# An encoder layer on eight cores: copies in bf16 of the branch-gate, branch and output weights, written in the first mixer tile and read in the later ones

## The chip, the cores and the metric

The kernel runs as one program on the 8 cores of one Trainium2 chip. Each core has five engines with queues of their own: TensorE (PE, with its weight loads as PEld), VectorE (DVE), ScalarE (ACT), GpSimd (POOL) and SyncE (SP). In this kernel POOL and SP mostly issue DMAs. The metric is device time in microseconds of the slowest core. The sequence is split: core c computes batch c // 2 and half c % 2 of its 4096 tokens, and there is no exchange between cores.

## The reference, cut to what matters

One layer: a half-step SwiGLU feed-forward, a mixer of three branches, and a second half-step feed-forward. The changed weights are `w_branch_gate` (1024 x 3072), the three `w_proj` matrices (512 x 1024 each) and `w_out` (1024 x 1024).

```python
x = x + 0.5 * rmsnorm(swiglu(rmsnorm(x, ffn1_pre), ...), ffn1_post)
h = rmsnorm(x, mix_pre)
q, k, v, gu, gv, qm = jnp.split(h @ w_in, splits, axis=-1)
br_attn = gqa_blocks(q, k, v) @ w_proj_attn
br_gmlp = gmlp_spatial_gate(gelu(gu), gelu(gv), ...) @ w_proj_gmlp
br_mem = memory_cross_attention(qm, km, vm) @ w_proj_mem
gates = jax.nn.sigmoid(h @ w_branch_gate + b_branch_gate).reshape(b, s, 3, D_MODEL)
merged = gates[:, :, 0] * br_attn + gates[:, :, 1] * br_gmlp + gates[:, :, 2] * br_mem
x = x + rmsnorm(merged @ w_out, mix_post)
x = x + 0.5 * rmsnorm(swiglu(rmsnorm(x, ffn2_pre), ...), ffn2_post)
```

## The kernel before, in words

Tokens are handled in tiles of 512 (`TT`). The first feed-forward runs over all 8 tiles of the batch (`NA`), because the keys and values of the whole sequence are needed. The mixer runs over the core's own 4 tiles (`NB`, index `tb`). In mixer tile tb, `project(tb)` makes the projections from `hM`; then `stage(tb)` interleaves the attention groups with other matmul pieces. In tile 0 these pieces are the 24 branch gates (`gates(0, q, ...)`, 8 matmuls each, two pieces per gate). In tiles 1 to 3 they are the second feed-forward of the tile before, `t = NA + tb - 1`. Then `merge(tb)` multiplies by the branch weights (24 chunks q of 4 matmuls, line 561), and for tb above 0 it also makes the gates (24 chunks of 8 matmuls, line 538), four chunks ahead of the branch chunks. `wo(tb)` (line 575) is the output projection, 64 matmuls, and the next tile's `project` (lines 452, 461, 470) follows at once. After the fourth tile the last feed-forward runs alone.

Weights pass through `wun`, a ring of 6 units of 2048 bf16 columns. All of them are float32 in DRAM; POOL's DMA turns them into bf16 on the way. `unit_plan` gives each load its units (`place`) and the matmul chunks that must be over before it may be issued (`unit_before`); POOL issues the loads in this order and waits at each for those chunks. A load of a `bg` (a sixth of the branch gates) or of `wo` takes two units and 1024 KB there, one of `pr` (a sixth of the branch weights) takes one unit and 512 KB. In tiles 1 to 3 the second half of `wo` goes to `AT` instead (line 1583), once the last `down` has read `AT`.

SP issues the activations' transfers in a fixed order. In each mixer tile it reloads the residual (`xr<-x1s`, line 1493, four DMAs of 512 KB; in tiles 1 to 3 each waits until the tile before has stored the same buffer), loads the rotary table `rgain`, waits until gate 23 is over and loads the next tile's normalised input (`hM<-hms`, line 1498, 1024 KB of bf16). Then it waits for the outputs of the tile and stores them (line 1503). `project` of the next tile waits for `hM` through the semaphore `hml`.

Of the kernel before, what the change touches and what calls it, by code (L numbers as in the profile page):

```python
# [8 lines left out]
BF16 = mybir.dt.bfloat16  # L9
# [14 lines left out]
NB = OWN // TT  # L24
# [70 lines left out]
def unit_plan():  # L95

    place, before, now = {}, {}, {}
    turn = 0

    def load(key, n, end):  # L100
        nonlocal turn
        u = turn if turn + n <= NUNIT else 0
        turn = (u + n) % NUNIT
        place[key] = (u, n)
        before[key] = []
        for x in range(u, u + n):
            if now.get(x) is not None and now[x] not in before[key]:
                before[key].append(now[x])
            now[x] = end

    def pair(t, jj):
        last = 1 if t == 0 else t
        load(("wg", t, jj), 1, ("g", last, 2 * jj + 1))
        load(("wu", t, jj), 1, ("u", last, 2 * jj + 1))

    for t in range(NA):
        if t != 1:
            for jj in range(NJ // 2):
                pair(t, jj)
    for tb in range(NB):  # L120
        load(("gv", tb), 2, ("gv", tb, 3))
        load(("qm", tb), 2, ("qm", tb, 3))
        load(("q", tb), 2, ("q", tb, 3))
        if tb == 0:
            load(("bg", tb, 0), 2, ("bg", tb, 3))
            load(("bg", tb, 1), 2, ("bg", tb, 7))
            load(("gm", tb), 2, ("gm", tb, 3))
            for g in range(2, 6):
                load(("bg", tb, g), 2, ("bg", tb, 4 * g + 3))
            for g in range(6):  # L130
                load(("pr", tb, g), 1, ("pr", tb, 4 * g + 3))
        else:
            for jj in range(NJ // 2):
                pair(NA + tb - 1, jj)
                if jj == 1:
                    load(("gm", tb), 2, ("gm", tb, 3))
            load(("bg", tb, 0), 2, ("bg", tb, 3))
            for g in range(6):
                if g < 5:
                    load(("bg", tb, g + 1), 2, ("bg", tb, 4 * g + 7))  # L140
                load(("pr", tb, g), 1, ("pr", tb, 4 * g + 3))
        load(("wo", tb, 0), 2, ("wo", tb, 3))
        if tb == 0:
            load(("wo", tb, 1), 2, ("wo", tb, 3))
    for jj in range(NJ // 2):
        pair(NA + NB - 1, jj)
    return place, before


def build_pass(known):  # L150
    nc = bass.Bass("TRN2", target_bir_lowering=False)
    T = Ticks(known)
# [24 lines left out]
    out = nc.dram_tensor("out", [OWN, D], F32, kind="ExternalOutput").ap()  # L177
    x1s = nc.dram_tensor("x1s", [OWN, D], F32).ap()
    hms = nc.dram_tensor("hms", [NB, 128, 8 * TT], BF16).ap()

    place, unit_before = unit_plan()
    slot = {}

    with ExitStack() as es:
        def sb(name, shape, dt):
            return es.enter_context(nc.sbuf_tensor(name, list(shape), dt))
# [5 lines left out]
        wun = sb("wun", [128, NUNIT, 2048], BF16)  # L192
        hT = sb("hT", [128, 8, TT], BF16)
        hM = sb("hM", [128, 8, TT], BF16)
        AT = sb("AT", [128, NJ, TT], BF16)
# [74 lines left out]
        s = Named()  # L270
# [1112 lines left out]
        def sp(e):  # L1383
# [28 lines left out]
            def load_rope(kind, n, before):  # L1412
                if before is not None:
                    ev = ("kvr", before[1], 1) if before[0] == "k" else ("qr", before[1], 3)
                    e.wait_ge(s[ev[0]], T.at(*ev))
                e.dma_start(out=rgain[:, :, :].rearrange("p b n -> p (b n)"), in_=rope[n]
                            ).then_inc(s["rope"], T.up("rope", kind, n, by=16))
# [10 lines left out]
            for b in range(4):  # L1428
# [4 lines left out]
                        in_=rows_d[:, 4096:4352].partition_broadcast(128)).then_inc(s["gqk"], T.up("gqk", by=16))  # L1433
            load_rope("k", 0, None)
            for t in range(NA):
# [7 lines left out]
                if t == 0:  # L1443
# [3 lines left out]
                                in_=rows_d[:, 3584:4096].partition_broadcast(128)).then_inc(s["bs"], T.up("bs", by=16))  # L1447
# [29 lines left out]
                if t == 1:  # L1477
# [2 lines left out]
            e.dma_start(out=gpost[0][:, :], in_=rows_d[:, 2048:3072].partition_broadcast(128)  # L1480
                        ).then_inc(s["gp0"], T.up("gp0", 1, by=16))
            load_rope("q", 0, ("k", NA - 1))
            for tb in range(NB):
                for b in range(4):
                    r0 = tb * TT + b * 128
                    if tb:
                        e.wait_ge(s[f"ost{b}"], T.at(f"ost{b}", tb - 1))
                    elif b < 2:
                        e.wait_ge(s["htok"], T.at("htok", ("x", NA - 1), b + 2))
                    else:  # L1490
                        e.wait_ge(s["htok"], T.at("htok", ("x1", NA - 1), b))
                    e.wait_ge(s[f"x1st{b}"], T.at(f"x1st{b}", tb))
                    e.dma_start(out=xr[:, b, :], in_=x1s[r0:r0 + 128, :]
                                ).then_inc(s[f"xr{b}"], T.up(f"xr{b}", "b", tb, b, by=16))
                if tb + 1 < NB:
                    load_rope("q", tb + 1, ("q", tb))
                    e.wait_ge(s["bg"], T.at("bg", tb, 23))
                    e.dma_start(out=hM[:, :, :].rearrange("p k n -> p (k n)"), in_=hms[tb + 1]
                                ).then_inc(s["hml"], T.up("hml", tb + 1, by=16))
                for b in range(4):  # L1500
                    e.wait_ge(s["xres"], T.at("xres", "dn", NA + tb, b))
                    r0 = tb * TT + b * 128
                    e.dma_start(out=out[r0:r0 + 128, :], in_=xr[:, b, :]
                                ).then_inc(s[f"ost{b}"], T.up(f"ost{b}", tb, by=16))
# [4 lines left out]
        def pool(e):  # L1509
            def load(key, src):  # L1510
                for ev in unit_before[key]:
                    e.wait_ge(s[ev[0]], T.at(*ev))
                u, n = place[key]
                e.dma_start(out=wun[:, u:u + n, :].rearrange("p a n -> p (a n)"), in_=src  # L1514
                            ).then_inc(s[f"w{u}"], T.up(f"w{u}", key, by=16))

            def load_wd(which, j, n):
                e.dma_start(out=wd[:, j:j + n, :].rearrange("p j n -> p (j n)"), in_=wdn[which][:, j * D:(j + n) * D]
                            ).then_inc(s["wd"], T.up("wd", which, j, by=16))

            def load_pair(t, which, jj):
                load(("wg", t, jj), wg[which][jj])
                load(("wu", t, jj), wu[which][jj])
# [10 lines left out]
            fp32 = {"gv": w_gv, "qm": w_qm, "q": w_q, "gm": w_gu, "bg": w_bg, "pr": w_pr, "wo": w_out}  # L1534
# [22 lines left out]
            for tb in range(NB):  # L1557
                load(("gv", tb), fp32["gv"][0])
                load(("qm", tb), fp32["qm"][0])
                load(("q", tb), fp32["q"][0])  # L1560
                if tb == 0:
                    for g in range(2):
                        load(("bg", tb, g), fp32["bg"][g])
                    load(("gm", tb), fp32["gm"][0])
                    for g in range(2, 6):
                        load(("bg", tb, g), fp32["bg"][g])
                        if g in (2, 4):
                            load_wd(1, 11 * (g // 2 - 1), 11)
                    for g in range(6):
                        load(("pr", tb, g), fp32["pr"][g])  # L1570
                else:
                    for jj in range(NJ // 2):
                        load_pair(NA + tb - 1, 1, jj)
                        if jj == 1:
                            load(("gm", tb), fp32["gm"][0])
                    load(("bg", tb, 0), fp32["bg"][0])
                    for g in range(6):
                        if g < 5:
                            load(("bg", tb, g + 1), fp32["bg"][g + 1])
                        load(("pr", tb, g), fp32["pr"][g])  # L1580
                        if g == 0:
                            e.wait_ge(s["dn"], T.at("dn", NA + tb - 1, 3, 1))
                            e.dma_start(out=AT[:, 14:22, :].rearrange("p k n -> p (k n)"), in_=fp32["wo"][1]
                                        ).then_inc(s["wo1"], T.up("wo1", tb, by=16))
                load(("wo", tb, 0), fp32["wo"][0])
                if tb == 0:
                    load(("wo", tb, 1), fp32["wo"][1])
            for jj in range(NJ // 2):
# [16 lines left out]
        @block.sync  # L1605
        def _(e):
            sp(e)

        @block.gpsimd
        def _(e):  # L1610
            pool(e)
# [3 lines left out]
def build_program():  # L1615
    _, table = build_pass(None)
    nc, again = build_pass(table)
    assert table == again
    return nc
# [92 lines left out]
```

## Time and profile before

| what | value |
|---|---|
| median of 3 runs | 2770.08 us |
| lowest and highest | 2540.71 and 2805.73 us |
| the profiled execution | 2539.76 us |
| its span, slowest core (core 6) | 2537.6 us |
| PE busy | 2348.2 us, 93% |
| ACT busy, DVE busy | 1019.7 us (40%), 1056.5 us (42%) |
| POOL's DMA queue, SP's DMA queue | 204.10 MB and 73.57 MB |
| SP issues the four residual reloads of tile 0 | 1056.82 us, within 1.81 us |
| chain that ended last | PE 79%, DMA 8%, DVE 6%, issue 4%, ACT 3% |

The span runs from the first to the last instruction of one core; the execution takes 2.2 us more than the span of its slowest core. Bytes of a queue are those that arrive: a float32 weight that is turned into bf16 counts with half of the bytes that were read. "Landing" is the time from the issue of a DMA to its completion. The granted clock of TensorE is a share of its full 2.4 GHz, so 0.5 is the lower level of 1.2 GHz.

### The profile page before, as it was taken

How to read it: one execution, taken by the hardware profiler on the slowest of the kernel's cores; microseconds unless marked ns; L12 is line 12 of the kernel's file. 1: busy time of each engine (PE TensorE's matmuls, PEld its weight loads, DVE VectorE, ACT ScalarE, POOL GpSimd, SP SyncE). 2: the span in 40 equal slices, each digit the busy share in tenths (PEclk: the TensorE clock that was granted, in tenths of full speed). 3: DMA queues.
4: the chain of work that ended last, by engine and by line, in shares of the span. 5: the costliest groups of instructions: out<-in, count | busy, mean ns of one | idle time of the engine just before them, and what ended most of it. 6: DMA issues, size and time to landing. Idle time of an engine off the chain costs nothing.

```text
span 2537.6 us, 35317 instructions; the slowest of 8 cores (2508.6 to 2537.6 us)
## 1 busy us (share of the span) xinstructions
PE 2348.2 (93%) x11552; PEld 1028.2 (41%) x11552; DVE 1056.5 (42%) x1811; ACT 1019.7 (40%) x1468; POOL 179.9 (7%) x341
## 2 busy tenths in 40 slices
PE   5999999999999999777879999989999889999898
PEld 2444544444545444332234333343333333333343
DVE  3124434443434342433176334465334373444522
ACT  2122222222222222367723676344766245664311
POOL 1110000101010000000001000001000000000010
PEclk9999999999999999899999999999999899999999
DMA  9763697869485766481046430776321865314771
GB/s 202 133 115 116 148 186 157 155 154 165 106 148 120 142 109 137 99 153 24 17 97 114 89 59 26 146 137 113 61 49 48 172 118 97 65 32 105 137 122 44
DMA packets 68427, 279.91 MB, mean 110 GB/s; under 512 B 7712, under 2 KB 7968, under 8 KB 60832
## 3 DMA queue, kind: packets, MB, share of 16 engines
q0 software_dynamic: 47952, 204.10, 47.1%
q1 hardware_dynamic: 20304, 73.57, 8.6%
q8 instruction: 103, 1.69, 0.3%
q14 instruction: 68, 0.56, 0.1%
HBM read 460.75 MB, written 20.97 MB: 190 GB/s over the span
## 4 chain that ended last, share of the span: by engine, by line
PE 79%; DMA 8%; DVE 6%; issue 4%; ACT 3%; DVEq 0%; ACTq 0%; POOL 0%; SPq 0%; POOLq 0%
PE ps L366 32%; PE ps L393 18%; PE ps L528 9%; PE ps L511 6%; PE ps L538 5%; DMA wun<-w_pr 3%; DMA wun<-wu 3%; ACT mx L781 2%; PE ps L561 2%; DMA xr<-xin 1%; PE ps L330 1%; PE ps L470 1%; PE ps L403 1%; PE ps L340 1%; DVE yb L1212 1%
## 5 line engine op out<-in xcount | busy, mean ns | idle before, releaser
L366 PE MATMUL ps<-hT,wun 128*128 128x512 bf16 (+1 forms) x3904 | 882.9, 381 | 13.3 <-DMA wun<-wu 5.3
L781 ACT ACTIVATE mx<-ps 128x1024 bf16<-128x1024 f32 x528 | 513.7, 1022 | 182.9 <-PE ps L511 160.7
L366 PEld LDWEIGHTS ps<-hT,wun 128*128 128x128 bf16 x3904 | 382.2, 99 | 462.9 <-issue 31.8
L393 PE MATMUL ps<-wd,AT 128*128 128x512 bf16 x1936 | 435.3, 379 | 0.0
L719 ACT ACTIVATE sg<-ps 128x512 f32<-128x512 f32 x198 | 117.9, 597 | 556.5 <-PE ps L366 556.4
L947 DVE TENSOR_TENSOR AT<-sg,ps 128x512 bf16<-128x512 f32 x176 | 120.6, 687 | 392.1 <-PE ps L366 378.5
L393 PEld LDWEIGHTS ps<-wd,AT 128*128 128x128 bf16 x1936 | 188.9, 98 | 225.6
L528 PE MATMUL ps<-mx,V 128*128 128x512 bf16 x1024 | 267.8, 384 | 3.7 <-ACT mx L781 3.7
L538 PE MATMUL ps<-hM,wun 128*128 128x512 bf16 x768 | 195.8, 401 | 22.5 <-DMA wun<-w_bg 13.1
L511 PE MATMUL ps<-QO,KT 64*128 64x512 bf16 x1024 | 176.5, 386 | 34.2 <-ACT mx L781 32.3
L671 ACT ACTIVATE junk<-ps 128x1024 bf16<-128x1024 f32 (+1 forms) x76 | 67.6, 890 | 288.4 <-PE ps L393 218.9
L1514 POOL DMA_DIRECT2D wun<-wg x121 | 65.1, 538 | 1141.0 <-PE ps L366 995.5
L528 PEld LDWEIGHTS ps<-mx,V 128*128 128x128 bf16 x1024 | 80.9, 98 | 146.7 <-issue 83.2
L538 PEld LDWEIGHTS ps<-hM,wun 128*128 128x128 bf16 x768 | 77.8, 102 | 123.2 <-issue 43.0
L953 DVE TENSOR_TENSOR yb<-ps,gpost 128x1024 f32<-128x1024 f32 x36 | 44.1, 1225 | 184.2 <-ACT junk L671 184.2
L511 PEld LDWEIGHTS ps<-QO,KT 64*128 64x128 bf16 x1024 | 45.6, 93 | 176.8 <-issue 175.9
L671 ACT ACTIVATE junk<-xr 128x1024 bf16<-128x1024 f32 x80 | 84.4, 1055 | 79.1 <-DVE xr L969 56.9
L1154 DVE RECIPROCAL fin<-fin 128x128 f32<-128x128 f32 x128 | 112.7, 922 | 1.8
L858 ACT ACTIVATE AT<-ps,hb 128x512 bf16<-128x512 f32 x72 | 49.5, 687 | 157.5 <-PE ps L538 151.6
L1198 DVE SCALAR_TENSOR_TENSOR hT<-AT,ps 128x512 f32<-128x512 bf16 x94 | 63.6, 687 | 105.4 <-PE ps L561 102.5
L1344 DVE SCALAR_TENSOR_TENSOR sg<-sg,ps 128x512 f32<-128x512 f32 x66 | 45.3, 687 | 131.1 <-ACT sg L725 131.1
L330 PE MATMUL ps<-ident,htok 128*128 128x128 bf16 x656 | 51.7, 230 | 51.5 <-DVE htok L931 37.5
(160 smaller groups left out, 1779.3 us busy)
## 6 DMA issues: line engine op xcount, KB each, us to landing
wun<-wg POOLq DMA_DIRECT2D x121, 512.0 KB, 7.2
wun<-wu POOLq DMA_DIRECT2D x121, 512.0 KB, 8.5
xr<-xin SPq DMA_DIRECT2D x64, 512.0 KB, 8.5
wun<-w_bg POOLq DMA_DIRECT2D x24, 1024.0 KB, 9.6
wun<-w_pr POOLq DMA_DIRECT2D x24, 512.0 KB, 9.4
x1s<-xr SPq DMA_DIRECT2D x16, 512.0 KB, 2.7
xr<-x1s SPq DMA_DIRECT2D x16, 512.0 KB, 15.8
out<-xr SPq DMA_DIRECT2D x16, 512.0 KB, 2.6
```

The lines of the kernel that those rows point to most:

```text
L330: i = e.transpose(out=pt[:, k * 128:(k + 1) * 128], in_=htok[:, b, k * 128:(k + 1) * 128], identity=ident[:, :])
L366: i = e.matmul(p[:, n0:n1], lhsT=weights(key, 8)[:, k, c * 128:(c + 1) * 128], rhs=src[:, k, n0:n1], start=(k == 0), stop=(k == 7))
L393: i = e.matmul(p, lhsT=act_t(t, j)[:, b * 128:(b + 1) * 128], rhs=wd[:, j, a * 512:(a + 1) * 512], start=(j == 0), stop=(j == NJ - 1))
L511: i = e.matmul(p[:, a, :], lhsT=KT[a * 64:(a + 1) * 64, kb * 128:(kb + 1) * 128], rhs=QO[a * 64:(a + 1) * 64, h, :], start=True, stop=True)
L528: i = e.matmul(ps[:, 6 + a, :], lhsT=V[:, kb, a * 64:a * 64 + 128], rhs=mx[:, n, a * 512:(a + 1) * 512], start=(kb == 0), stop=(kb == 31))
L538: i = e.matmul(bank("bg", tb, q), lhsT=weights(("bg", tb, q // 4), 8)[:, k, (q % 4) * 128:(q % 4 + 1) * 128], rhs=hM[:, k, :], start=(k == ...
L671: e.activation(out=junk[:, 0:width], in_=src, func=AF.Square, scale=scale, accum_out=st[:, c + i:c + i + 1]).then_inc(s["sq"], T.up("sq", ...
L719: e.activation(out=sg[x][:, :], in_=bank("g", t, j), func=AF.Silu).then_inc(s["silu"], T.up("silu", t, j))
L781: e.activation(out=mx[:, n % NP, :], in_=ps[:, b:b + 2, :].rearrange("p a n -> p (a n)"), func=AF.Exp, scale=SC_M if kb is None else SC_A) ...
L947: e.tensor_tensor(out=act_t(t, j), in0=sg[x][:, :], in1=bank("u", t, j), op=ALU.mult).then_inc(s["at"], T.up("at", t, j))
L1154: e.reciprocal(out=f[:, 1, c], in_=f[:, 1, c]).then_inc(s["fr"], T.up("fr", tb, o, part))
L1514: e.dma_start(out=wun[:, u:u + n, :].rearrange("p a n -> p (a n)"), in_=src).then_inc(s[f"w{u}"], T.up(f"w{u}", key, by=16))
```

## The change

While tile 0 runs, SP also stores each of the 14 units' contents of `bg`, `pr` and `wo` from `wun` into new DRAM tensors in bf16 (`kept`: 6 copies of 1024 KB for `bg`, 6 of 512 KB for `pr`, 2 of 1024 KB for `wo`). Each store waits for the load (`w{u}`) and counts on a semaphore of its unit (`k{u}`). Loads in tiles 1 to 3 read the copies with the same POOL instruction. A load that takes a unit over from a tile-0 weight now waits for that weight's store too. POOL waits for all 14 stores ahead of the first load of a copy.

```diff
@@ unit_plan
-            if now.get(x) is not None and now[x] not in before[key]:
-                before[key].append(now[x])
-            now[x] = end
+            for ev in now.get(x, ()):
+                if ev not in before[key]:
+                    before[key].append(ev)
+            now[x] = [end, (f"k{u}", key)] if key[0] in ("bg", "pr", "wo") and key[1] == 0 else [end]
@@ build_pass
+    kept = {name: nc.dram_tensor(f"b_{name}", [n, 128, w], BF16).ap()
+            for name, n, w in (("bg", 6, 4096), ("pr", 6, 2048), ("wo", 2, 4096))}
@@ sp
+            def keep(name, i):
+
+                key = (name, 0, i)
+                u, n = place[key]
+                e.wait_ge(s[f"w{u}"], T.at(f"w{u}", key))
+                e.dma_start(out=kept[name][i], in_=wun[:, u:u + n, :].rearrange("p a n -> p (a n)")
+                            ).then_inc(s[f"k{u}"], T.up(f"k{u}", key, by=16))
+
             for tb in range(NB):
...
+                if tb == 0:
+                    for i in range(2):
+                        keep("bg", i)
                 if tb + 1 < NB:
                     load_rope("q", tb + 1, ("q", tb))
+                if tb == 0:
+                    for i in range(2, 6):
+                        keep("bg", i)
+                    for i in range(6):
+                        keep("pr", i)
+                    for i in range(2):
+                        keep("wo", i)
+                if tb + 1 < NB:
                     e.wait_ge(s["bg"], T.at("bg", tb, 23))
                     e.dma_start(out=hM[:, :, :].rearrange("p k n -> p (k n)"), in_=hms[tb + 1]
                                 ).then_inc(s["hml"], T.up("hml", tb + 1, by=16))
@@ pool
-                    load(("bg", tb, 0), fp32["bg"][0])
+                    if tb == 1:
+                        for name, i in [("bg", i) for i in range(6)] + [("pr", i) for i in range(6)] + [("wo", 0), ("wo", 1)]:
+                            k = f"k{place[name, 0, i][0]}"
+                            e.wait_ge(s[k], T.at(k, (name, 0, i)))
+                    load(("bg", tb, 0), kept["bg"][0])
                     for g in range(6):
                         if g < 5:
-                            load(("bg", tb, g + 1), fp32["bg"][g + 1])
-                        load(("pr", tb, g), fp32["pr"][g])
+                            load(("bg", tb, g + 1), kept["bg"][g + 1])
+                        load(("pr", tb, g), kept["pr"][g])
...
-                            e.dma_start(out=AT[:, 14:22, :].rearrange("p k n -> p (k n)"), in_=fp32["wo"][1]
+                            e.dma_start(out=AT[:, 14:22, :].rearrange("p k n -> p (k n)"), in_=kept["wo"][1]
                                         ).then_inc(s["wo1"], T.up("wo1", tb, by=16))
-                load(("wo", tb, 0), fp32["wo"][0])
+                load(("wo", tb, 0), kept["wo"][0] if tb else fp32["wo"][0])
```

SP's queue from the residual reloads of mixer tile 0 to the output stores of that tile, before: `xr<-x1s` are the reloads, `s_bg` is the wait for gate 23.

```order
L1493 DMA xr<-x1s 128x1024 [waits s_htok,s_x1st3]
L1416 DMA rgain<-rope 128x512 [waits s_qr]
L1498 DMA hM<-hms 128x4096 [waits s_bg]
L1503 DMA out<-xr 128x1024 [waits s_xres] x4
```

The same stretch of SP's queue with the change; `b_bg`, `b_pr` and `b_wo` are the new DRAM tensors, and `s_w0` to `s_w5` say that a weight has landed in its unit.

```order
L1504 DMA xr<-x1s 128x1024 [waits s_htok,s_x1st3]
L1491 DMA b_bg<-wun 128x4096 [waits s_w4]
L1491 DMA b_bg<-wun 128x4096 [waits s_w0]
L1419 DMA rgain<-rope 128x512 [waits s_qr]
...
L1491 DMA b_pr<-wun 128x2048 [waits s_w5]
L1491 DMA b_wo<-wun 128x4096 [waits s_w0]
L1491 DMA b_wo<-wun 128x4096 [waits s_w2]
L1520 DMA hM<-hms 128x4096 [waits s_bg]
L1525 DMA out<-xr 128x1024 [waits s_xres] x4
```

Two stores now stand ahead of the rotary table, and twelve between it and the load of `hM`; the last of them waits for the second half of `wo`.

POOL's queue at the merge of tile 1, before; `s_dn` is the end of the tile's `down`.

```order
L1514 DMA wun<-w_pr 128x2048 [waits s_g]
L1583 DMA AT<-w_out 128x4096 [waits s_dn]
L1514 DMA wun<-w_bg 128x4096 [waits s_u,s_bg]
L1514 DMA wun<-w_pr 128x2048 [waits s_bg]
L1514 DMA wun<-w_bg 128x4096 [waits s_bg]
```

The same place with the change.

```order
L1536 DMA wun<-b_pr 128x2048 [waits s_g]
L1609 DMA AT<-b_wo 128x4096 [waits s_dn]
L1536 DMA wun<-b_bg 128x4096 [waits s_u,s_bg]
L1536 DMA wun<-b_pr 128x2048 [waits s_bg]
L1536 DMA wun<-b_bg 128x4096 [waits s_bg]
```

Here nothing moves; only the sources differ, and with them the bytes that are read.

## Rows read from the trace of the kernel before

**Rows 1.** Span and mean granted clock of core 3.

```profile
core 3: 2534.5 us, clock 0.978
```

**Rows 2.** PE's waits for weight loads, core 6: line waited for, us, times, longest.

```profile
PE ps L538 <- DMA wun<-w_bg: 13.1, 3, 4.7
PE ps L561 <- DMA wun<-w_pr: 5.4, 7, 2.0
```

**Rows 3.** The same, core 3.

```profile
PE ps L538 <- DMA wun<-w_bg: 10.5, 4, 4.1
PE ps L561 <- DMA wun<-w_pr: 6.7, 5, 3.0
```

**Rows 4.** PE's timeline, core 6, merge of tile 1: start, duration, operations, idle before.

```profile
1596.48 8.80 PE L538 MATMUL ps<-hM,wun 128*128 128x512 bf16 x40
...
1618.57 3.57 PE L538 MATMUL ps<-hM,wun 128*128 128x512 bf16 x8 [4.66 <-DMA wun<-w_bg]
...
1670.16 1.67 PE L575 MATMUL ps<-wun,AT 128*128 128x512 bf16 x7 [1.16 <-DVE hT L1198]
```

**Rows 5.** A stretch of that merge by engine: busy, granted clock, DMA share, GB/s.

```profile
1618.00:1627.00 9.00, 7.65 (x18) 2.50 (x19) 1.38 (x2) 0.69 (x1) 0.00 (x0) 0.51 1.05 244
```

**Rows 6.** First gate and first output matmul of merge 2 and merge 3, core 6.

```profile
1955.14 8.80 PE L538 MATMUL ps<-hM,wun 128*128 128x512 bf16 x40
...
2031.65 1.67 PE L575 MATMUL ps<-wun,AT 128*128 128x512 bf16 x7 [1.16 <-DVE hT L1198]
...
2316.88 8.80 PE L538 MATMUL ps<-hM,wun 128*128 128x512 bf16 x40
...
2388.28 1.67 PE L575 MATMUL ps<-wun,AT 128*128 128x512 bf16 x7 [1.16 <-DVE hT L1198]
```

**Rows 7.** DMA queues over the span: packets, MB, share of 16 engines.

```profile
q0 software_dynamic: 47952, 204.10, 47.1%
q1 hardware_dynamic: 20304, 73.57, 8.6%
```

**Rows 8.** DMA issues in the merge of tile 1: POOL's and SP's timelines.

```profile
1596.33 0.53 POOL L1583 DMA_DIRECT2D AT<-w_out  x1 [88.50 <-PE ps L393]
1604.10 0.53 POOL L1514 DMA_DIRECT2D wun<-w_bg  x1 [7.24 <-PE ps L538]
1602.47 6.81 SPq L1493 DMA_DIRECT2D xr<-x1s  x4
```

**Rows 9.** DMAs issued from 1602.3 to 1609 us: KB each, median us to landing.

```profile
xr<-x1s SPq DMA_DIRECT2D x4, 512.0 KB, 20.5
wun<-w_bg POOLq DMA_DIRECT2D x1, 1024.0 KB, 14.2
```

**Rows 10.** From tile 0 to tile 1: timelines of POOL and PE.

```profile
1301.52 0.53 POOL L1514 DMA_DIRECT2D wun<-w_out  x1 [9.16 <-PE ps L561]
1311.26 0.53 POOL L1514 DMA_DIRECT2D wun<-w_gv  x1 [9.21 <-PE ps L561]
1311.88 13.97 PE L575 MATMUL ps<-wun,AT 128*128 128x512 bf16 x64 [1.16 <-DVE hT L1198]
1325.69 1.89 PE L452 MATMUL ps<-wun,hM 128*128 128x512 bf16 x8
```

**Rows 11.** Landings there: DMAs issued from 1274 to 1275 and from 1301 to 1302 us.

```profile
hM<-hms SPq DMA_DIRECT2D x1, 1024.0 KB, 4.8
wun<-w_out POOLq DMA_DIRECT2D x1, 1024.0 KB, 8.4
```

**Rows 12.** Stores and landings elsewhere: the page's DMA issues; all DMAs of tile hM.

```profile
x1s<-xr SPq DMA_DIRECT2D x16, 512.0 KB, 2.7
DMA to landing us min/median/max: 4.8/11.0/29.3
```

**Rows 13.** Gates of tile 0: PE's first use of the third `bg`; landing from issue at 1075.32 us.

```profile
1100.40 1.03 PE L538 MATMUL ps<-hM,wun 128*128 128x512 bf16 x4
wun<-w_bg POOLq DMA_DIRECT2D x1, 1024.0 KB, 9.5
```

## The prediction

> **What bounds the kernel now.** I read the page first: PE is busy 93% of the span and makes 79% of the chain that ended last, so only what makes PE wait or run slowly can move the time. DMA makes 8% of that chain, and the change touches nothing but DMAs. The next view is therefore PE's waits for weight loads. On the slowest core they are 13.1 us for the branch-gate weights and 5.4 us for the branch weights, 18.5 us together [rows 2]; core 3, the next one that will matter, has 17.2 us [rows 3] in a span of 2534.5 us [rows 1]. All of them lie in the merges of tiles 1 to 3. In tile 0, where the same weights are spread over the attention stage, the waits show none.
>
> Then I read one merge as a timeline. PE runs from 1596.48 us until it stands still for 4.66 us before the 8 matmuls at 1618.57 us, which then take 3.57 us [rows 4]. The granted clock from 1618 to 1627 us is 0.51 [rows 5], so the engine comes back from that pause at its lower level of 1.2 GHz. The wait thus costs more than its own length. How much, the length of a merge tells: 24 gates of 8 matmuls and 24 branch chunks of 4 are 288 matmuls. The 64 matmuls of one output projection take 1325.69 - 1311.88 = 13.81 us, 0.216 us each [rows 10], so 288 need 62.2 us. A wait of 1.16 us for VectorE and a short one before it end every merge [rows 4, 6]; I count 1.35 us. The floor is 63.55 us from the first gate to the first output matmul. The three merges of core 6 take 1670.16 - 1596.48 = 73.7, 2031.65 - 1955.14 = 76.5 and 2388.28 - 2316.88 = 71.4 us [rows 4, 6]. Over the floor that is 10.1 + 13.0 + 7.9 = 31.0 us. Of these 18.5 are waits and 12.5 the low clock behind them. 31 us is all that this core can win here, 1.2% of the time.
>
> **What the copies remove.** A load of `bg` reads 2.1 MB of float32 now and will read 1.05 MB; `pr` goes from 1.05 to 0.52 MB, each half of `wo` from 2.1 to 1.05. Does a DMA take its time by what it reads or by what it writes into the chip's memory? POOL's queue, nearly all float32 turned to bf16, moved 204.10 MB in 47.1% of 16 engines' span: 204.10 / (0.471 x 2537.6) = 0.171 MB per us. SP's queue, where both sides have the same width, moved 73.57 MB in 8.6%: 0.337 MB per us [rows 7]. Doubling the first for the bytes read gives 0.342. The two agree by the bytes read, so I take half the time for a bf16 copy. The nearest single row says the same: `hM`, 1.05 MB in bf16, landed in 4.8 us [rows 11], against 8.4 us for a 1.05 MB half of `wo` that is read as 2.1 MB [rows 11].
>
> A fixed part may not halve. The Trainium skill (DMA: Bandwidth & Descriptors, Anatomy of one DMA) gives about 2.0 us and then bytes at 436 GB/s; an estimate by it is 2.0 + 2.4 = 4.4 us for a copy of 1.05 MB. The trace agrees, with 4.8 us for `hM`.
>
> Does half the time suffice? The critical load is the third `bg` of a merge. It can be issued only when the first has been used, at 1604.10 us, and landed 14.2 us later [rows 8, 9], 1618.3 us. PE could have used it at 1618.57 - 4.66 = 1613.9 us [rows 4], so 9.8 us is what it may take. Ahead of it stand the half of `wo` issued at 1596.33 us and the residual reloads from 1602.47 us on [rows 8]. With the change the 1.05 MB of `wo` are done in about 5 us, at 1602, before the reloads begin. From 1602.5 on one output store and three reloads (0.52 MB each) share the engines with the 1.05 MB of `bg`. If all of them went first, 3.14 MB at 0.34 MB per us are 9.2 us: 1611.7, or 1613.7 with 2 us for the issue and the completion. If the queues share evenly, twice 1.05 MB are 6.2 us from 1604.1: 1612.3 with the same 2 us. Both are ahead of 1613.9, one of them barely. The second `pr` follows with 0.52 MB, by the even share at about 1615.4 us, and is needed at 1613.9 + 8 x 0.216 = 1615.6. From there on 1.57 MB come per four gates (4 x 12 x 0.216 = 10.4 us), a demand of 0.15 MB per us on 0.34. So the large waits go, and what can be left is a pause well under 2 us; the merge then is bound by PE itself, and behind it by the last VectorE step, in the floor already. I leave 1 us for the three merges; the bound is 10 us, if each keeps a third of its excess.
>
> **What the stores cost in tile 0.** They are 14 DMAs on SP, 6.3 + 3.1 + 2.1 = 11.5 MB, all inside tile 0, where there is DMA time to spare. What can be late is a load that takes over a unit, or SP's next transfer.
> - Opening. The first `bg` is stored after the four reloads; the third `bg` takes its units. Before, that one was issued at 1075.32 us and landed 9.5 us later, 1084.8 us, while PE uses it at 1100.40 us [rows 13]. It may come 15.6 us later at no cost. The two stores queue behind 2.1 MB of reloads issued from 1056.8 us (the table above); 4.2 MB at 0.34 are 12.3 us, 1071 with 2 us for the completion, ahead of 1075. Cost 0.
> - Middle. `bg` 3 to 5 and the `pr` land long before their use; cost 0 for the same cover.
> - Handing over to tile 1. The load of `hM` moves behind the store of the second half of `wo`. Before, `hM` was issued at the end of the gates and landed early. Now SP must wait until that half lands: 1301.52 + 8.4 = 1309.9 us [rows 10, 11], and up to 3 us later, since the store of the first half (1.05 MB, 3 us at the rate above) runs beside it. That is 1313 at the latest, and `wo` would begin up to 1 us late. From about 1310 on, the store (1.05 MB), `hM` (1.05) and the load of `gv`, issued at 1311.26 us [rows 10] (2.1), are 4.2 MB: 12.3 us, so 1322 to 1327 us with completion. `project` of tile 1 needs `hM` at 1325.69 us [rows 10]. The lower bound is nothing (the store of 0.52 MB landed in 2.7 us [rows 12]; no reason I see makes it a gain), the upper bound is a landing of 29.3 us, the longest of tile `hM` [rows 12], counted from 1313: 1342, 17 us late, and 5 us for the low clock as in the first merge. I take 2 us, near the end where the rows of this place lie.
> - SP's other transfers of tile 0, the output stores, wait for a feed-forward that runs in tile 1, so nobody waits for what SP now does longer. The 14 waits on POOL stand ahead of a load that is issued long after the last store; they cost nothing.
>
> **Sum.** The profiled execution took 2539.76 us. Core 6: -31.0 + 1 + 2 = -28, or 2511.8 us. Core 3 has 17.2 us of waits; with core 6's ratio of excess to waits, 31.0 / 18.5, it loses 28.8 us and ends no later than core 6; with its waits alone it would end at 2534.5 - 17.2 + 3 + 2.2 = 2522.5 us. I forecast 2512 us, 1.1% less. This goes by the profiled execution, which stands beside the lowest of the three runs (2540.71), 8% below their median of 2770.08; at the median's level the same difference of about 28 us would be expected.
>
> **Rivals.**
> - *The waits shrink but don't go.* For it: the even-share sum leaves 0.2 to 1.6 us at two loads, the cores of this trace differ by themselves, and a merge with one pause of 2 to 3 us keeps the low clock behind it. If each merge keeps half of its excess, the time is 2539.8 - 15.5 + 2 = 2526 us. Chance 0.17.
> - *A copy is no faster to load than the float32 weight*, because the bytes that are written on the chip set the pace. Against it stand the two rates of [rows 7]; for it, that no DMA of this trace on POOL's own queue reads bf16. Then the waits stay and the hand-over costs its 2 to 5 us: 2543 us. Chance 0.08. The Trainium skill (DMA: Bandwidth & Descriptors, Bandwidth) puts the ports into the chip's memory at 435 GB/s and says that the memory side binds at about 358 GB/s for a core; by it this rival falls, and the trace agrees, with 342 GB/s of reads.
> - *Slower, by SP's order.* The last store and `hM` go one after the other into busy engines. If each took the 29.3 us of [rows 12], `hM` would land at 1313 + 58.6 = 1371.6 us, 46 us after PE wants it, and with 5 us of low clock the time is 2512 - 2 + 51 = 2561 us. It ends above the time before from a landing of about 1350 us on. Against it: both are alone with `gv` there. Chance 0.03.
> - *The change does not do what it says*, for instance that loads still read float32 or the stores are not over: the sources are plain in the code, so 0.01, and 2540 us.
> - *More than the merges*: other loads profit too, for half of the reads are gone. The only other DMA waits lie in the first feed-forward, before any copy exists, so at most the floor of all cores: 2500 us. Chance 0.04.
>
> **How the numbers follow.** The forecast has 0.67, with 2504 to 2522 us of its own (the excess may be 5 us larger on another core; the hand-over 0 to 10). The range takes in the shrunken waits and the case of no gain: 2502 to 2543 us. A measurement of this kernel can tell about 2% from no change, here 2489 to 2591 us. All cases lie within, the ends a little beyond: faster 0.05, same 0.92, slower 0.03.
>
> **What the profile afterwards would show.** Right: the waits for `b_bg` and `b_pr` fall from 18.5 us to under 3 on core 6, the three merges take 63.5 to 65 us at a granted clock near 1.0, POOL's queue has a smaller share of the engines at the same 204 MB, and a load of a copy lands in 5 to 7 us. SP's queue has 11.5 MB more. The first `project` of tile 1 waits for `hM` for at most a few us. Wrong: if copies land as late as before, the rate goes by written bytes; if PE waits long at line 452 in tile 1, the order on SP decides; if the merges are short and the time is still the same, the gain was given back in another stage.

## The result, and the profile after

The change makes the kernel 0.7% faster: the ratio to the kernel before is 0.9928, 95% interval 0.9914 to 0.9942. That is less than the 2% from which a difference was to be called one, and less than the 1.1% of the forecast. The median of the runs is 2522.59 us against 2545.35 us before; both sets hold some disturbed, much longer runs, which the ratios and the means over executions leave out. The profiled execution took 2523.61 us. Its slowest core is core 5, with a span of 2521.5 us; before, core 6 had 2537.6.

The waits for the changed weights on the slowest core, after, to be laid beside [rows 2] (18.5 us); the columns are the same.

```profile
PE ps L541 <- DMA wun<-b_bg: 3.2, 3, 1.6
...
PE ps L578 <- DMA wun<-w_out: 2.4, 1, 2.4
...
PE ps L564 <- DMA wun<-b_pr: 1.8, 2, 1.5
```

The gate and branch weights now cost 5.0 us of waiting instead of 18.5, and a wait that was not there before has come: the output projection of tile 0 waits 2.4 us for `w_out`. The merge of tile 1 on core 5, PE's timeline, answers to [rows 4].

```profile
1601.66 8.80 PE L541 MATMUL ps<-hM,wun 128*128 128x512 bf16 x40
...
1620.66 1.89 PE L541 MATMUL ps<-hM,wun 128*128 128x512 bf16 x8 [1.57 <-DMA wun<-b_bg]
...
1667.06 1.67 PE L578 MATMUL ps<-wun,AT 128*128 128x512 bf16 x7 [1.16 <-DVE hT L1201]
```

The pause at the third gate weight is 1.57 us, was 4.66, and the 8 matmuls behind it take 1.89 us, not 3.57. The granted clock around it, to compare with the 0.51 of [rows 5], is full.

```profile
1618.00:1627.00 9.00, 7.43 (x35) 3.09 (x33) 2.91 (x5) 2.06 (x3) 1.05 (x2) 1.00 0.77 283
```

How busy the DMA engines are in this merge, from its first gate to its first output matmul: first before on core 6, then after on core 5. The last three numbers of a line are the granted clock, the busy share of the 16 DMA engines and GB/s.

```profile
1596.48:1670.16 73.68, 66.54 (x289) 28.55 (x288) 35.99 (x61) 16.64 (x26) 6.72 (x13) 0.93 0.90 176
1601.66:1667.06 65.40, 62.66 (x289) 27.93 (x288) 35.97 (x61) 16.66 (x26) 6.70 (x13) 1.00 0.57 198
```

The share times the length is how long the engines are busy for the merge; it is a near measure, since the share can pass 1 in a short stretch (1.05 in [rows 5]). In the mean of the 24 merges of the 8 cores it was 64.7 us before, more than PE's floor of 63.55 us, and it is 37.0 us now.

The queues over the span, beside [rows 7]: SP moves 11.5 MB more, POOL the same bytes in less time. That the copies are read shows in the profile's bytes read from DRAM, 460.75 MB before and 426.14 MB after.

```profile
q0 software_dynamic: 47952, 204.10, 44.2%
q1 hardware_dynamic: 22320, 85.10, 9.8%
```

The hand-over from tile 0 to tile 1 on core 5, timelines of SP and PE, beside [rows 10]; the fifth line is the start of the projection by engine, with the same last three numbers as above:

```profile
1301.47 13.53 SPq L1491 DMA_DIRECT2D b_wo<-wun  x2
1315.09 1.50 SPq L1520 DMA_DIRECT2D hM<-hms  x1
1315.07 15.46 PE L578 MATMUL ps<-wun,AT 128*128 128x512 bf16 x64 [2.41 <-DMA wun<-w_out]
1330.36 1.89 PE L455 MATMUL ps<-wun,hM 128*128 128x512 bf16 x8
1315.07:1318.00 2.93, 2.93 (x7) 0.98 (x8) 0.88 (x2) 0.00 (x0) 0.00 (x0) 0.50 0.96 131
```

The store of the first half of `wo` leaves at 1301.5 us, while the second half is loading: that load landed after 11.1 us, 8.4 before [rows 11]. PE starts the projection late and takes 15.46 us for it instead of 13.97, since after the pause of 2.41 us it begins at a granted clock of 0.50. The input of tile 1 is asked for at 1315.1 us and lands in time here; on core 4 alone it does not.

```profile
PE ps L455 <- DMA hM<-hms: 2.9, 1, 2.9
```

One core is not enough to judge this by, since which core is slowest changes from run to run. So I read the same marks from the timelines of all 8 cores: the first gate and the first output matmul of merges 1, 2 and 3 ("merges", the sum of the three intervals, floor 190.7 us), and the time from tile 0's first branch chunk to tile 1's first projection ("hand-over"). Each is a mean over the cores with the lowest and highest core, all in us.

| kernel | merges | hand-over | mean span |
|---|---|---|---|
| before | 218.2 (209.2 to 223.3) | 50.3 (50.2 to 50.5) | 2528.7 |
| the change | 195.5 (194.0 to 198.2) | 52.6 (50.2 to 55.7) | 2505.2 |
| difference | -22.7 | +2.3 | -23.5 |

The rest, -3.1 us, lies in other stretches: the first feed-forward (-1.8), the attention stage of tile 0 (-1.9), which holds stores, the stages of tiles 1 to 3 (+0.5) and the last feed-forward (+0.1).

These are two profiled executions, and one can be lucky. The span of every core is on record for 21 other executions of the kernel before (on two chips) and for 10 of the change, the profiled one among them. There the mean core takes 2524.9 us before and 2507.6 us with the change, 17.3 us less, and the slowest core lies 12.1 and 12.3 us above the mean. So the profiled pair shows a gain of the mean core some 6 us larger than usual, and the slowest core gains as much as the mean one.

### The profile page after: what moved, and what is told of

It reads as the page before. It is cut to its first block, busy times and chain, and to the rows that moved or that the text cites. A ratio compares the mean times of both kernels' runs of the same rounds, so it can differ in the third digit from the quotient of the medians.

```text
span 2521.5 us, 35376 instructions; the slowest of 8 cores (2489.6 to 2521.5 us)
## 1 busy us (share of the span) xinstructions
PE 2344.4 (93%) x11552; PEld 1028.1 (41%) x11552; DVE 1056.2 (42%) x1811; ACT 1020.7 (40%) x1468; POOL 179.7 (7%) x341
## 3 DMA queue, kind: packets, MB, share of 16 engines
q0 software_dynamic: 47952, 204.10, 44.2%
HBM read 426.14 MB, written 32.51 MB: 182 GB/s over the span
## 4 chain that ended last, share of the span: by engine, by line
PE 82%; DMA 6%; DVE 5%; issue 3%; ACT 3%; DVEq 0%; ACTq 0%; SPq 0%; POOL 0%; POOLq 0%
PE ps L369 33%; PE ps L396 18%; PE ps L531 9%; PE ps L541 6%; PE ps L514 6%; DMA wun<-wu 3%; ACT mx L784 2%; PE ps L564 2%; PE ps L333 1%; DMA xr<-xin 1%; PE ps L473 1%; PE ps L406 1%; PE ps L455 1%; PE ps L343 1%; PE ps L527 1%
## 5 line engine op out<-in xcount | busy, mean ns | idle before, releaser
L541 PE MATMUL ps<-hM,wun 128*128 128x512 bf16 x768 | 186.9, 387 | 13.3 <-ACT AT L838 7.8
L1201 DVE SCALAR_TENSOR_TENSOR hT<-AT,ps 128x512 f32<-128x512 bf16 x94 | 63.5, 686 | 80.5 <-PE ps L564 77.6
```

The source lines that it names most:

```text
L541: i = e.matmul(bank("bg", tb, q), lhsT=weights(("bg", tb, q // 4), 8)[:, k, (q % 4) * 128:(q % 4 + 1) * 128], rhs=hM[:, k, :], start=(k == ...
```

## The experiments

Every experiment gives a ratio to the kernel before, timed on the same chip, and a profile from which I took the same marks:

| run | merges | DMA per merge | hand-over | ratio, 95% interval |
|---|---|---|---|---|
| the change | 195.5 | 37.0 | 52.6 | 0.9928 (0.9914 to 0.9942) |
| stores only | 215.7 | 63.0 | 51.8 | 0.9997 (0.9976 to 1.0017) |
| before, late reloads | 218.5 | 64.6 | 50.1 | 1.0055 (1.0010 to 1.0099) |
| other hand-over | 196.3 | 36.5 | 50.7 | 0.9930 (0.9895 to 0.9965) |
| the same, late reloads | 193.7 | 36.5 | 50.8 | 0.9902 (0.9872 to 0.9932) |
| only gate copies read | 204.3 | 49.7 | 52.9 | 0.9986 (0.9926 to 1.0047) |
| only output copies read | 209.3 | 56.4 | 52.1 | 1.0012 (0.9973 to 1.0052) |
| other units in tile 2 | 191.7 | 36.5 | 51.3 | 0.9893 (0.9874 to 0.9913) |
| the same, no output copy | 191.2 | 42.7 | 50.3 | 0.9891 (0.9863 to 0.9920) |

"DMA per merge" is the busy share of the DMA engines times the length of a merge, in us, as above.

**Stores only.** The stores stay, the loads read float32 again; all other lines are those of the change.

```diff
-                        load(("pr", tb, g), kept["pr"][g])
+                        load(("pr", tb, g), fp32["pr"][g])
```

> The 14 stores of tile 0 and all waits on them stay, but tiles 1 to 3 load the float32 weights as before. It tells the price of the stores alone. My theory: the merges of tiles 1 to 3 are as long as before (mean over the cores 218 us for the three), tile 0's merge and output projection take 52 to 53 us from the first branch chunk to tile 1's first projection (50.2 before, 52.6 with the change), and the ratio to the kernel before is 1.000 to 1.003. Rival, that the stores also slow the attention stage of tile 0 and so ate the missing gain: that stage, 251.6 us in the mean of the cores before, grows by 3 us or more and the ratio is 1.003 to 1.006.

The merges are 2.5 us shorter than in the trace before, with the same loads and the same order in them; the mean of the cores can differ that much between two executions. The hand-over costs 1.5 us in the mean, and tile 0's attention stage takes 249.8 us against 251.5 before. The rival, that the stores slow that stage, falls. PE's waits on its slowest core:

```profile
PE ps L541 <- DMA wun<-w_bg: 12.5, 3, 4.9
...
PE ps L564 <- DMA wun<-w_pr: 3.5, 6, 1.4
PE ps L578 <- DMA wun<-w_out: 3.2, 1, 3.2
```

The new wait for `w_out` is there without a single copy being read: it belongs to the stores. This run also gives the price of a copy. Its POOL queue moves the same bytes as the change's, but all from float32:

```profile
span 2535.7 us, 35376 instructions; the slowest of 8 cores (2511.0 to 2535.7 us)
...
q0 software_dynamic: 47952, 204.10, 47.7%
```

Single cores differ here, so the mean of all cores counts. In the three traces with float32 loads alone (before, this one and the next) the queue's packets take 1210 us of all 16 engines, in the four that read all copies 1112 us. The copies are 3 x 11.5 = 34.6 MB of the 204.10. As float32 they take 34.6 / 204.10 x 1210 = 205 us, as bf16 205 - 98 = 107 us, 52% of it.

The time to landing falls less than the engines' time. For the gate weights in tiles 1 to 3, core 6 before and core 5 with the change:

```profile
DMA to landing us min/median/max: 7.6/10.3/15.9
DMA to landing us min/median/max: 5.0/7.2/11.2
```

The shortest landing is 5.0 us for a copy and 7.6 us for the float32 weight, 66%.

**The kernel before with late reloads.** The residual reloads of tiles 1 to 3 move behind gate 11.

```diff
+                if tb:
+                    e.wait_ge(s["bg"], T.at("bg", tb, 11))
+                    reload(tb)
```

> The kernel before, with float32 loads and no stores; only the four residual reloads of tiles 1 to 3 (2.1 MB) are issued after gate 11 of the merge instead of ahead of its third weight load. My theory, that a merge is short of bytes read in its first 20 us and the reloads are 2.1 MB of about 9: the third gate weight lands 3 to 5 us earlier, but the whole merge still asks for 18.9 MB of float32 in 64 us, so some wait comes back behind gate 11; the three merges take 200 to 212 us in the mean (218 before), ratio 0.993 to 0.998. Rival, that the position of the reloads alone made the waits: the merges come down to 195 us or less, as with the copies, ratio 0.991 or lower. Rival, that the reloads do not matter: 218 us, ratio 1.000.

My theory missed its own number: the merges take 218.5 us, not 200 to 212, and it is the rival "the reloads do not matter" that has the right one. The waits have only moved. On the slowest core there are 14 of them instead of 10, and shorter:

```profile
PE ps L538 <- DMA wun<-w_bg: 9.6, 6, 3.1
PE ps L561 <- DMA wun<-w_pr: 9.1, 8, 2.6
```

A merge with float32 weights reads and writes about 20.7 MB (four `bg` and two halves of `wo` at 2.1, five `pr` at 1.05, reloads 2.1, the output store and the table 0.8), which at 0.342 MB per us [rows 7] is 60.5 us; the engines' own busy time is 64.6 us in this trace, more than PE's 63.55 us. Moving 2.1 MB within it frees nothing. The 0.55% that this kernel was slower rests on three executions (2543.7 to 2563.3 us) and does not lie in the merges: in its profile the first feed-forward, which comes before the edit, took 5.6 us more in the mean, and the last one 3.2 us. Both come from stretches at a lower granted clock on cores 4 to 7. The first feed-forward of core 6 took 1046.5 us at 0.96, against 1022.9 us at 0.99 before, and the last one of core 5 took 165.1 us at 0.86, against 149.3 us at 0.96. What lowered the clock there is open, but nothing of the edit runs in the first of these stretches, so the 0.55% is no measure of it.

**The other hand-over.** `hM` goes ahead of the last four stores, and both stores of `wo` wait until its second half has landed.

```diff
                     e.dma_start(out=hM[:, :, :].rearrange("p k n -> p (k n)"), in_=hms[tb + 1]
                                 ).then_inc(s["hml"], T.up("hml", tb + 1, by=16))
+                if tb == 0:
+                    for i in range(4, 6):
+                        keep("pr", i)
+                    key = ("wo", 0, 1)
+                    e.wait_ge(s[f"w{place[key][0]}"], T.at(f"w{place[key][0]}", key))
+                    for i in range(2):
+                        keep("wo", i)
```

> The change, with the next input's load of tile 0 put back ahead of the last four stores, and the two stores of the output weight issued only when its second half has landed. My theory of the 2.3 us (mean) that tile 0's merge and output projection grew: the store of the first half runs beside the load of the second. Here both waits go, the stretch is 50.2 to 50.5 us on all cores and no core waits for w_out or hM; the ratio to the kernel before is 0.990 to 0.993 (the change: 0.9928). Rival, that the stores hurt wherever they are put: the stretch keeps 52 us or the wait shows up at the projections of tile 1.

The hand-over falls from 52.6 to 50.7 us, six of eight cores to 50.5 or less. One still takes 52.5 and waits 1.8 us for `w_out`, though I expected none to wait. There the load took 10.5 us to land with no store of `wo` beside it. So the order explains most of the cost and not all. The ratio cannot tell 2 us apart: one of the eight executions that it counts, the profiled one, took 2541.2 us and the others 2516.3 to 2520.6.

**The same with late reloads.** The two edits together.

> The change with the same hand-over as in the last one, and the residual reloads of tiles 1 to 3 issued after gate 11. My theory of the 1.6 us per merge over the floor of 63.55 that the change left: the third gate weight and the second branch weight share the DMA engines with the reloads. Without them the three merges take 191 to 192 us in the mean (195.4 with the change, 190.7 the floor), and the ratio is 0.988 to 0.991. Rival, that a fixed part of each load makes the residue: the merges keep 195 us and the ratio is that of the hand-over alone.

Merges 1 and 3 come down to 63.7 and 63.6 us in the mean, the floor. The order of the reloads, which was worth nothing with float32, is worth 1.0 to 1.5 us in each of these two once there is room (65.1 and 64.6 us with the other hand-over alone). Merge 2 stays at 66.4 us (66.6), so the sum misses the 191 to 192 that I expected. POOL and PE of core 7 there:

```profile
1947.29 0.53 POOL L1548 DMA_DIRECT2D wun<-b_bg  x1 [7.24 <-PE ps L541]
1956.78 0.53 POOL L1548 DMA_DIRECT2D wun<-b_pr  x1 [8.97 <-PE ps L541]
...
1960.47 1.02 PE L564 MATMUL ps<-QmO,wun 128*128 128x512 bf16 x4 [1.64 <-DMA wun<-b_pr]
```

The second branch weight is issued 9.5 us after the third gate weight, not right behind it, because in tile 2 the ring gives it a unit that the second gate weight still holds. It then has 2.0 us to land and takes 3.4.

**Only one kind of copy is read.** Both keep all stores. The first reads the gate weights as bf16, the rest as float32:

```diff
-                load(("wo", tb, 0), kept["wo"][0] if tb else fp32["wo"][0])
+                load(("wo", tb, 0), fp32["wo"][0])
```

> The change with all its stores, but tiles 1 to 3 read only the branch-gate weights as bf16; branch and output weights are read as float32. Each merge then reads 6 x 1.05 MB less of its 20 MB or so. My theory after the first runs: before the change a merge needs nearly all the bandwidth of its 64 us (20.7 MB with the reloads at 0.342 MB per us are 60 us), so the excess over the floor of 190.7 us falls steeply with the first bytes saved: the three merges take 198 to 203 us in the mean (195.5 with all copies, 215.7 to 218.2 with none), ratio 0.993 to 0.996. Rival, that the half of the output weight ahead of the third gate weight makes the waits: 207 us or more.

The second reads only the output weight as bf16:

> The change with all its stores, but only the output weight is read as bf16 in tiles 1 to 3 (2.1 MB less per merge, of which 1.05 MB stand ahead of the third gate weight). My theory, bytes of the whole merge: the three merges take 208 to 213 us in the mean, ratio 0.997 to 1.000. Rival, that what stands ahead of the third gate weight decides: 203 us or less.

6.3 MB less per merge for the gates bring the merges from 215.7 (stores only) to 204.3 us, a little outside what I expected; 2.1 MB less per merge for the output weight bring them to 209.3 us, inside. Neither rival holds: the merges get shorter step by step with the engines' time (63.0, 56.4, 49.7 and 37.0 us of DMA per merge; 215.7, 209.3, 204.3 and 195.5 us for the three). By the MB the output weight comes out higher, 6.4 / 3 / 2.1 = 1.0 us against 11.4 / 3 / 6.3 = 0.6 us. Half of it stands ahead of the third gate weight, so its place may be why. This is not shown: with the 2.5 us by which two executions differ the 1.0 can be 0.6 to 1.4 and the 0.6 can be 0.5 to 0.7, and the first bytes saved may be worth more than later ones wherever they stand. Both ratios missed what I expected, 0.993 to 0.996 and 0.997 to 1.000; their intervals are wide enough to reach into it, so the times say nothing about the two.

**Other units in tile 2**, on top of both edits: a table gives four weights another unit, and the ring goes on from there, so tile 3 gets other units too.

```diff
+MOVED = {("pr", 2, 1): (5, 2), ("bg", 2, 4): (0, 5), ("pr", 2, 3): (5, 2), ("pr", 2, 4): (4, 5)}
+        if key in MOVED:
+            u, turn = MOVED[key]
```

> The hand-over with the late reloads again (merges 63.7, 66.4 and 63.6 us in the mean), and in tile 2 four weights take other units of the ring, so that the second branch weight no longer waits for a unit that the second gate weight still holds. My theory of the 1.8 us that merge 2 keeps in every variant: it is that wait for a unit and no matter of bytes. Merge 2 falls to 63.6 us like the others, the three together to 191.0 us, and the ratio to the kernel before is 0.987 to 0.991. Rival, that merge 2 is slower by its traffic: it keeps 65.4 us or more.

Merge 2 falls to 63.8 us in the mean. The hand-over's mean of 51.3 us holds one core with 55.3. Its trace puts a wait of 3.6 us down to VectorE, but the wait ends with the second half of `w_out`: issued at 1299.44 us, it landed 12.3 us later, at 1311.7, and PE started at 1312.18. On the other cores it landed in 7.6 to 9.3 us. This core issued no store between the two times, so what slowed the load is open. In the same place POOL of core 7 now issues the branch weight at once:

```profile
1945.87 0.53 POOL L1553 DMA_DIRECT2D wun<-b_bg  x1 [7.24 <-PE ps L546]
1946.38 0.53 POOL L1553 DMA_DIRECT2D wun<-b_pr  x1
```

**The same without a copy of the output weight.** No store of `wo`, float32 in every tile.

```diff
-                load(("wo", tb, 0), kept["wo"][0] if tb else fp32["wo"][0])
+                load(("wo", tb, 0), fp32["wo"][0])
-                    for i in range(2):
-                        keep("wo", i)
```

> The last version without the copy of the output weight: no store of it in tile 0, and its float32 is read in all tiles. My theory of the hand-over: what still costs there (50.8 us in the mean against 50.2, on three of eight cores) is the two stores of the output weight beside the load of tile 1's first weight; without them every core takes 50.2 to 50.5 us. In the merges the half of the output weight that goes ahead of the third gate weight reads 2.1 MB again, done by the time that load is issued, since the reloads are later: 191 to 193 us for the three. Ratio 0.987 to 0.991. Rival, that the copy of the output weight is needed in the merges: they take 195 us or more.

All hand-overs take 50.0 to 50.4 us, as before the change, and all merges 63.6 to 64.9. The second half of `w_out` lands in 7.6 to 8.9 us on all cores (7.4 to 9.1 before, 9.2 to 12.6 with the change). Of the waits for DMAs on the slowest core, the first two belong to the first feed-forward; one of 0.4 us is left of those that the change is about:

```profile
PE ps L374 <- DMA wun<-wu: 6.5, 3, 3.1
PE ps L374 <- DMA wun<-wg: 5.2, 2, 3.0
PE ps L569 <- DMA wun<-b_pr: 0.4, 1, 0.4
```

Its ratio, 0.9891, is the lowest of all and its median 2512.92 us. It beats the kernel before clearly. Against the change the intervals of the ratios overlap a little (up to 0.9920 and from 0.9914), and it was counted in three executions alone, 2512.6 to 2513.1 us; merges and hand-over are 4.3 and 2.3 us shorter. From the last kernel but one no ratio tells it apart.

## Why the prediction was right or wrong

**The bound, right.** The merges were held up by the loads, and the low clock behind the long pauses made them dearer. With the change the granted clock is 1.00 in 23 of the 24 merges, and the floor of 63.55 us that was worked out from 288 matmuls is real: most merges of the last two kernels take 63.6 us.

**Half the time for a copy, right for the engines and not for the landing.** On the engines a copy takes 52% of the float32 load's time. To land it takes 5.0 us of 7.6, 66%, and the third gate weight has to land, not only to pass. The Trainium skill (DMA: Bandwidth & Descriptors, Anatomy of one DMA), with 2.0 us fixed and 436 GB/s, gives an estimate of 4.4 us for a copy and 2.0 + 4.8 = 6.8 us for 2.1 MB read, 65%. The shortest landings agree with that share, each 0.6 to 0.8 us above the estimate. (`hM`, the prediction's example with 4.8 us, goes by SP's queue.) Both sums of the prediction had the third gate weight in time, one barely; core 5 waited 1.57 us for it.

**1 us left in the three merges, too small.** It was 4.8 us in the mean. Of this 1.8 us or a little more is the unit of merge 2, which the plan of units showed and I didn't look up, since I worked out merge 1 and took the others to be like it. The rest, about 1 us a merge, is the reloads beside the third gate weight. The kernel with other units shows the first, the one with late reloads the second.

**-31 us, the largest miss of the sum.** It was the excess of core 6, one of the cores that lost most. The mean core had 218.2 - 190.7 = 27.5 us, and 25.0 us in the trace with the stores only, whose merges hold the same loads. With what was left and the hand-over, -27.5 + 4.8 + 2.3 = -20.4 us by the one trace and -17.9 us by the other, beside the 17.3 us by which the mean core fell over many executions. The sum of the prediction gave 28. From core 6 before to core 5 after: merges -25.0, hand-over +2.7, the stretch up to tile 0's first branch chunk +2.0, the stages of tiles 1 to 3 +3.1, the last feed-forward +1.0; together -16.2 us, the difference of the spans (2537.6 and 2521.5) but for rounding. About 6 us of it are variation of cores and executions, nearly all in stretches that the change doesn't touch. Core 3, which I gave 28.8 us by core 6's ratio, had 26.1 us.

**+2 us for the hand-over, right in size,** 2.3 us in the mean, and in its cause: a store of `wo` beside a load of `wo`, and `hM` behind them. I had put nearly all of it on `hM`. Three cores lost nothing. On four of the other five it was `w_out`, one step earlier: it landed 0.5 us before PE began the projection, and a low clock followed. On core 4 it was `hM`.

**Tile 0 at no cost, right.** The attention stage did not grow, in the change or with the stores alone.

**The rivals.** "The waits shrink but don't go", 2526 us, came nearer to the profiled 2523.6 us than the forecast's 2512, though its reason, half of the excess left, is not what happened: a sixth was left (4.8 of 27.5 us), and the excess had been taken too large. The 2523.6 us lie 1.6 us outside the 2504 to 2522 us that the forecast's own case was given (0.9928 of 2539.76 is 2521.5, just inside) and well inside the whole range, which was that wide for the sake of rivals that did not occur. The gain was 16 to 18 us, not 28. "A copy is no faster" falls with the 52%. The slower case by SP's order was seen in its place, but at 2.9 us, not 46. Nothing more than the merges was won: the first feed-forward differs by 1.8 us, less than it differs from execution to execution.

**The signs.** POOL's share, the bytes and the short wait for `hM` came as said. The waits on core 6 fell to 4.5 us, not under 3, and its merges took 65.1 to 66.0 us, not 63.5 to 65.

## What to carry to other kernels

Where a stage needs nearly all the time of the DMA engines, moving a transfer within it moves the wait and gains nothing; take bytes out first, and then the order begins to count. The busy share of the engines in that stage, times its length, shows this before any experiment: 64.7 us against a floor of 63.55. Work out the gain for the mean core, and from more than one execution if there are some, since the slowest core of one trace shows the excess at its largest. A transfer added beside a load that is needed next costs on that load, so ask of each copy whether its stage needs it: here, with the reloads late and the other units, the output weight did not need one.

## What the runs showed of the hardware

A DMA of POOL's queue with float32 in DRAM and bf16 on the chip took its time nearly by what it reads (0.342 MB per us of read bytes, 0.337 for transfers of equal width [rows 7]); one from bf16 to bf16 took 52% of its time on the engines, and 5.0 us to land at the shortest instead of 7.6. The 11.5 MB stored took 26 us of the 16 engines' time in the mean of the cores (SP's queue 220.4 us before, 246.6 with the change), or 0.44 MB per us. A pause of PE of 1.57 us left the granted clock at 1.00, one of 2.41 us in the hand-over was followed by 0.50, and one of 4.66 us by 0.51 [rows 4, 5].
